# Squares of x and of the decay: from ScalarE activations to GpSimd products

## The edit

The square of x (64 tiles) and the square of the decay (32 tiles) leave ScalarE's list and become `tensor_tensor` products of a tile with itself in GpSimd's list. The squares of x stand one slot earlier than before (9 to 12 and 18 to 21 in place of 10 to 13 and 19 to 22), ahead of the casts of the same slot; the square of the decay keeps slot 9 of its job, behind the cast. The waits are the same ones; the square of the decay now signals a semaphore of its own, and the count of ScalarE's decay steps goes from six to five per job.

```diff
--- before.py
+++ after.py
@@ -269,7 +269,7 @@
             s_v = sem("v_product"); s_vt = sem("v_ready")
             s_xg = sem("xg_product"); s_xe = sem("xg_ready")
             s_hb = sem("conv_halo"); s_tap = sem("conv_tap"); s_cv = sem("conv_step"); s_xb = sem("conv_cast")
-            s_g = sem("gate_product"); s_gv = sem("gate_exp"); s_lc = sem("decay_step"); s_w = sem("input_log"); s_ex = sem("input_scale"); s_u = sem("scan_input")
+            s_g = sem("gate_product"); s_gv = sem("gate_exp"); s_lc = sem("decay_step"); s_r2 = sem("decay_squared"); s_w = sem("input_log"); s_ex = sem("input_scale"); s_u = sem("scan_input")
             s_sc = sem("scan_step"); s_in = sem("scan_begin"); s_yp = sem("y_ready"); s_sy = sem("y_squared"); s_yss = sem("y_square_sum")
             s_ryl = sem("y_log"); s_ry = sem("y_rstd"); s_lrn = sem("lru_normed")
             s_ga1 = sem("gelu_square"); s_gd = sem("gelu_poly"); s_gc = [sem("gelu_sig%d" % i) for i in range(3)]; s_gt = sem("gelu_ready")
@@ -567,12 +567,6 @@
 
                 @block.scalar
                 def _(e):
-                    def x_square(n):
-                        e.wait_ge(q_xt[n % 5], 16 * (n // 5 + 1))
-                        if n >= 2:
-                            e.wait_ge(s_ssx, n - 1)
-                        e.activation(out=SQX[n % 2][:], in_=XT[n % 5][:], func=AF.Square).then_inc(s_sqx, 1)
-
                     def x_rstd(g):
                         if g > 0:
                             e.wait_ge(s_ht, 8 * g)
@@ -656,21 +650,16 @@
                             e.wait_ge(s_gv, 4 * j + 2)
                             e.activation(out=r, in_=r, func=AF.Ln, bias=1.0).then_inc(s_lc, 1)
                         elif step == 1:
-                            e.wait_ge(s_lc, 6 * j + 1)
+                            e.wait_ge(s_lc, 5 * j + 1)
                             e.activation(out=r, in_=r, func=AF.Exp, scale=-1.0).then_inc(s_lc, 1)
                         elif step == 2:
-                            e.wait_ge(s_lc, 6 * j + 2)
+                            e.wait_ge(s_lc, 5 * j + 2)
                             e.activation(out=r, in_=r, func=AF.Exp, scale=CL[:, k:k + 1]).then_inc(s_lc, 1)
                         elif step == 3:
                             e.wait_ge(s_gv, 4 * j + 4)
                             e.activation(out=i_, in_=i_, func=AF.Ln, bias=1.0).then_inc(s_lc, 1)
-                        elif step == 4:
-                            if j > 0:
-                                e.wait_ge(s_u, j)
-                            e.wait_ge(s_lc, 6 * j + 3)
-                            e.activation(out=TMP[:], in_=r, func=AF.Square).then_inc(s_lc, 1)
                         else:
-                            e.wait_ge(s_lc, 6 * j + 5)
+                            e.wait_ge(s_r2, j + 1)
                             e.activation(out=TMP[:], in_=TMP[:], func=AF.Ln, scale=-1.0, bias=1.0).then_inc(s_lc, 1)
 
                     def input_scale(j):
@@ -693,8 +682,6 @@
                         e.wait_ge(s_ryl, P + 1)
                         e.activation(out=RBY[:, 0:n], in_=RBY[:, 0:n], func=AF.Exp, scale=-0.5).then_inc(s_ry, 1)
 
-                    for n in range(4):
-                        x_square(n)
                     x_rstd(0)
                     for T in range(TEND):
                         w, t = T // 32, T % 32
@@ -715,12 +702,8 @@
                                 xg_out(w, 0, "G", t - 16)
                             else:
                                 xg_out(w, 1, "X", t - 28)
-                            if 10 <= t <= 10 + 3:
-                                x_square(8 * w + 4 + t - 10)
                             if t == 14:
                                 x_rstd(2 * w + 1)
-                            if w < 7 and 19 <= t <= 19 + 3:
-                                x_square(8 * w + 8 + t - 19)
                             if w < 7 and t == 25:
                                 x_rstd(2 * w + 2)
                         for k in range(4):
@@ -730,7 +713,7 @@
                             j = lru_job(T, 3 + q)
                             if j is not None:
                                 gate_exp(j, q)
-                        for off, step in ((5, 0), (6, 1), (8, 2), (8, 3), (9, 4), (10, 5)):
+                        for off, step in ((5, 0), (6, 1), (8, 2), (8, 3), (10, 5)):
                             j = lru_job(T, off)
                             if j is not None:
                                 decay(j, step)
@@ -829,7 +812,7 @@
                             e.scalar_tensor_tensor(out=XC[:, k, :, :], in0=XR[:, k, :, jj:jj + 512], scalar=CW[:, k, jj:jj + 1], in1=XC[:, k, :, :], op0=ALU.mult, op1=ALU.add).then_inc(s_cv, 1)
 
                     def input_log(j):
-                        e.wait_ge(s_lc, 6 * j + 6)
+                        e.wait_ge(s_lc, 5 * j + 5)
                         e.scalar_tensor_tensor(out=TMP[:], in0=TMP[:], scalar=0.5, in1=I[j % 2][:], op0=ALU.mult, op1=ALU.subtract).then_inc(s_w, 1)
 
                     def scans(j, part):
@@ -988,15 +971,33 @@
 
                 @block.gpsimd
                 def _(e):
+                    def x_square(n):
+                        e.wait_ge(q_xt[n % 5], 16 * (n // 5 + 1))
+                        if n >= 2:
+                            e.wait_ge(s_ssx, n - 1)
+                        e.tensor_tensor(out=SQX[n % 2][:], in0=XT[n % 5][:], in1=XT[n % 5][:], op=ALU.mult).then_inc(s_sqx, 1)
+
+                    def decay_square(j):
+                        if j > 0:
+                            e.wait_ge(s_u, j)
+                        e.wait_ge(s_lc, 5 * j + 3)
+                        e.tensor_tensor(out=TMP[:], in0=R[j % 2][:], in1=R[j % 2][:], op=ALU.mult).then_inc(s_r2, 1)
+
                     def gelu_out(w, p):
                         gi = 4 * w + p
                         n = 512 if w < 8 else NH
                         e.wait_ge(s_gc[2], gi + 1)
                         e.tensor_tensor(out=GG[p][:, 0:n], in0=GG[p][:, 0:n], in1=TG[p % 2][:, 0:n], op=ALU.mult).then_inc(s_gt, 1)
 
+                    for n in range(4):
+                        x_square(n)
                     e.wait_ge(s_zero, 3)
                     for T in range(TEND):
                         w, t = T // 32, T % 32
+                        if w < 8 and 9 <= t <= 9 + 3:
+                            x_square(8 * w + 4 + t - 9)
+                        if w < 7 and 18 <= t <= 18 + 3:
+                            x_square(8 * w + 8 + t - 18)
                         for s in range(2):
                             j = lru_job(T, 2 + s)
                             if j is not None:
@@ -1005,6 +1006,9 @@
                                     e.wait_ge(s_g, 4 * (j - 1))
                                 e.wait_ge(s_cv, 12 * P + 3 * k + 3)
                                 e.tensor_copy(XCb[j % 2][:, s, :], XC[:, k, s, :]).then_inc(s_xb, 1)
+                        j = lru_job(T, 9)
+                        if j is not None:
+                            decay_square(j)
                         j = lru_job(T, 11)
                         if j is not None:
                             e.wait_ge(s_ex, j + 1)
```

## The program it belongs to

```python
h = rmsnorm(x, norm1_g[l]) * (1.0 + sc1) + sh1          # mean of x*x over 1024 channels
z = h @ w_in[l]
q, k, v, xr, gr = jnp.split(z, [...], axis=-1)
...
def rg_lru(xb, w_a, b_a, w_x, b_x, lam):
    r = jax.nn.sigmoid(jnp.einsum('bshi,hij->bshj', xh, w_a).reshape(B, S, LRU_WIDTH) + b_a)
    i = jax.nn.sigmoid(jnp.einsum('bshi,hij->bshj', xh, w_x).reshape(B, S, LRU_WIDTH) + b_x)
    log_a = -LRU_C * r.astype(jnp.float32) * jax.nn.softplus(-lam.astype(jnp.float32))
    a = jnp.exp(log_a)
    u = jnp.sqrt(-jnp.expm1(2.0 * log_a)) * (i * xb).astype(jnp.float32)   # sqrt(1 - a*a)
    _, h = lax.associative_scan(combine, (a, u), axis=1)
```

## The kernel as it stood

| | |
|---|---|
| median of three runs | 3318.38 us |
| profiled execution, and its span | 3321.49 us, 3320.0 us |
| cores in it | 3302.8 to 3320.0 us |
| TensorE, VectorE, ScalarE, GpSimd busy | 88%, 55%, 68%, 9% |
| GpSimd product of 128x1024 (line 1011) | 32 times, 2.77 us on average |
| GpSimd cast of 128x512 (line 1007) | 64 times, 0.85 us on average |
| GpSimd product of 128x512 (line 995) | 32 times, 1.53 us on average |

### Profiler output for the unedited kernel

One profiled execution on the slowest core, in us unless ns is written; L12 is line 12 of the kernel. 1 busy time (PEld: TensorE's weight loads), 2 busy tenths in 40 slices (PEclk: granted clock), 3 DMA queues, 4 the chain that ended last, 5 costly groups with the idle time before them and its releaser, 6 DMA issues. The chain is left out here.

```text
span 3320.0 us, 47100 instructions; the slowest of 8 cores (3302.8 to 3320.0 us)
## 1 busy us (share of the span) xinstructions
PE 2926.8 (88%) x14778; PEld 1317.8 (40%) x14778; DVE 1836.9 (55%) x3003; ACT 2257.9 (68%) x2989; POOL 292.7 (9%) x314
## 2 busy tenths in 40 slices
PE   7897778788851899999999999967799999999999
PEld 7343333333320343444434434323334444444444
DVE  1268778877875332324324323236596776577665
ACT  0478878887874799999999999846443343344332
POOL 0012212221222000000000000000010110011000
PEclk9888888888875899999999999979799999999999
DMA  8333233323311513304313110079531111110111
GB/s 242 121 102 118 88 115 110 115 86 120 110 40 44 113 40 74 89 25 97 73 41 90 36 21 10 7 212 303 192 127 64 42 42 45 57 43 29 64 36 61
DMA packets 267896, 285.82 MB, mean 86 GB/s; under 512 B 88814, under 2 KB 177230, under 8 KB 266390
## 3 DMA queue, kind: packets, MB, share of 16 engines
q1 hardware_dynamic: 267654, 282.80, 28.9%
HBM read 196.65 MB, written 86.09 MB: 85 GB/s over the span
## 5 line engine op out<-in xcount | busy, mean ns | idle before, releaser
L1180 ACT ACTIVATE PP<-SB 128x1024 bf16<-128x1024 f32 x1096 | 1016.4, 1188 | 39.3 <-PE SB L1135 24.7
L1135 PE MATMUL SB<-QX,KX 96*128 96x512 bf16 x2176 | 655.2, 380 | 18.9 <-DMA QX<-NS_s 9.7
L1163 PE MATMUL OB<-PP,VX 128*128 128x512 bf16 x2176 | 647.3, 378 | 7.5 <-DVE OE L1203 7.5
L1505 PE MATMUL PU<-HX,WUP 128*128 128x512 bf16 x2816 | 621.7, 380 | 7.5 <-DVE AC L1613 6.8
L1550 ACT ACTIVATE AC<-PU,FCB,FCW 128x512 f32<-128x512 f32 x352 | 254.4, 773 | 491.1 <-PE PU L1505 491.1
L1505 PEld LDWEIGHTS PU<-HX,WUP 128*128 128x128 bf16 x2816 | 274.8, 98 | 344.9 <-issue 17.9
L1203 DVE COPY OE<-OB 128x512 f32<-128x512 f32 (+1 forms) x72 | 45.3, 629 | 625.7 <-PE OB L1160 625.2
L1610 DVE SCALAR_TENSOR_TENSOR AC<-PU,FCW,AC 128x511 f32<-128x511 f32 x352 | 248.6, 746 | 251.7 <-ACT AC L1550 244.4
L1135 PEld LDWEIGHTS SB<-QX,KX 96*128 96x128 bf16 x2176 | 211.4, 97 | 266.5 <-issue 22.9
L1517 PE MATMUL PY<-AR,WDN 128*128 128x512 bf16 x1408 | 313.5, 379 | 1.7 <-DVE AR L1566 1.5
L1163 PEld LDWEIGHTS OB<-PP,VX 128*128 128x128 bf16 x2176 | 157.3, 96 | 338.3 <-issue 311.7
(11 more groups left out here) (176 smaller groups left out, 3205.9 us busy)
## 6 DMA issues: line engine op xcount, KB each, us to landing
XT<-xT SPq DMA_DIRECT2D x64, 512.0 KB, 6.5
WS<-w_up SPq DMA_DIRECT2D x88, 256.0 KB, 3.3
WAP<-w_ada SPq DMA_DIRECT2D x64, 256.0 KB, 3.3
X<-xT SPq DMA_DIRECT2D x64, 256.0 KB, 5.0
X_s<-X SPq DMA_DIRECT2D x8, 2048.0 KB, 10.8
XP<-X_s SPq DMA_DIRECT2D x64, 256.0 KB, 2.7
out<-XP SPq DMA_DIRECT2D x64, 256.0 KB, 2.0
XP<-w_down SPq DMA_DIRECT2D x44, 256.0 KB, 3.0
```

What stands on the lines that cost most here:

```text
L1135: mm = e.matmul(s_[:, t, :], lhsT=kx[0:96, k0:k0 + 128], rhs=qx[0:96, c * 512:(c + 1) * 512], start=True, stop=not own0)
L1163: mm = e.matmul(ob[:], lhsT=vx[:, 2 * b + t, :], rhs=p_[:, t, :], start=first and t == 0, stop=False)
L1180: e.activation(out=PP[n % 3][:], in_=SB[n % 3][:], func=AF.Exp, scale=0.125)._wait_ge(s_qk, n + 1).then_inc(s_ep, 1)
L1505: mm = e.matmul(PU[i % 3][:, s, :], lhsT=WUP[:, kc, s * 2816 + m * 128:s * 2816 + (m + 1) * 128], rhs=HX[c % 2][:, kc, :], start=kc == 0, ...
```

## Expected

In the projection no engine was taken as full; ScalarE, VectorE and TensorE hand work on in order, so the limit changes hands. -55 + 45 + 20 + 15 gave +25 us, rounded up to 3350 us, range 3285 to 3430.

## Measured

Change in run time: +1.8%.

The changed kernel took 3380.76 us in its profiled execution, 3321.49 us before. The ratio of the two kernels is 1.0184, with a 95% interval of 1.0134 to 1.0234: 1.8% slower, 61 us. It is slower for certain; whether by more than 2% is open.

The account below looks back on a forecast made before the run.

Parts of the forecast that it names:

- Mutual slowing: In the projection, VectorE and GpSimd slow each other where they overlap; about 45 us of loss.
- VectorE's loss: In the projection, some 70 us over 260 us of GpSimd work, 9 per window, 5 or 6 where it ends the waits.
- The rate of 0.56 us for each us of overlap: Three convolution taps on VectorE: 4.05 us alone, 5.97 us with GpSimd working for some 3.4 us of them.
- ScalarE's relief: In the projection, 100 us leave ScalarE; if half to two thirds lies on the path, 50 to 65 us gained.
- GpSimd's order: The cast for the gate product stands behind a square waiting for x: 3 us in each of seven windows, 20 us.
- runs nearly solid in slots 10 to 17: ScalarE within a projection window, before VectorE's normalised tiles end the wait at slot 20; busy 109 of 130 us.
- Squares that take longer inside the chain: Between x and the normalised tiles, squares take 1.7 us longer on GpSimd: 10 to 20 us, summed as 15.

## Looking back

### Why the prediction was right in sign and range, and where it missed

**The outcome and its main cause.** The kernel became 1.8% slower (3318 us to about 3380 us), where about 1% slower was forecast (3350 us, range 3285 to 3430; the terms gave 3343, rounded up). The time went to VectorE. It has the same instructions as before, but while GpSimd multiplies, its instructions with two SBUF inputs and its multiplications by a column wait; its busy time rose from 1836.9 to 1944.3 us, and in one window of the projection from 89.6 of 111.0 us to 106.2 of 119.6 us. The proof is a kernel in which nothing was moved and only 184 GpSimd products of 128x512 were added that nobody waits for: it lost 1.5%, 50 us. Letting each of the 96 squares multiply 16 columns in place of 1024, with all their waits kept, gave back the whole loss and more (0.4% faster than before); adding the same idle products to that kernel brought 1.9% back.

**Mutual slowing: right, and too small.** The forecast counted 45 us. The two measurements of it with the idle products give 50 us (added to the kernel before) and 62 us (1.0143 / 0.9956 = 1.0188 of 3318 us, added to the kernel with squares of 16 columns, where ScalarE is relieved). Two steps of that term were mis-sized. The first is VectorE's loss, put at 70 us for 260 us of GpSimd, "half of them beside operations that suffer": VectorE lost 107 us for 212 us of added GpSimd time. The rate of 0.56 us for each us of overlap, from one group of convolution steps that lost 1.9 us, was itself too high, as it left out a GpSimd cast that ran beside the last 1.1 us of them; over 4.5 us of overlap it is 0.43. The second is the share of VectorE's loss that reaches the kernel's time, put at 45 of 70 us: with the idle products it was 50 of 71 and 62 of 75 us.

**ScalarE's relief, and GpSimd's order.** The forecast gave back 50 to 65 us of the 100 us that ScalarE is spared. It said too that the cast for a gate product would move behind a square that waits for x, and counted 20 us, so about 35 us of gain for the two together. The runs measure the two only together. The kernel with squares of 16 columns has all the relief and the new waits, and is 15 us faster than before, with VectorE still busy 19 us longer than before. With the idle products in both, the kernel with the short squares is 3 us faster than the one that leaves the squares on ScalarE (1.0143 against 1.0151), with VectorE busy 23 us longer (1930.3 against 1907.7 us). Each figure thus carries some slowing. If these 19 and 23 us cost 0.7 to 0.8 of themselves, as VectorE's loss to the idle products did, the net gain without any slowing is 19 to 31 us; this is an estimate. So the net gain was overrated, but by less than the slowing was underrated. The reading behind it, that ScalarE "runs nearly solid in slots 10 to 17", took a full engine for a limiting one: each of the three engines was idle for a fifth of the time (a window is 111 us, and the 130 us that were read are somewhat more than one, which changes no share).

The wait came, larger than forecast: TensorE waited 66.8 us for the casts, up to 9.5 us at once, 22.0 us before. Taking it away brought nothing. With the squares behind the casts that wait fell to 18.5 us, and the ratio was 1.0194 against 1.0184; waits for VectorE's HT tiles (49.0 us against 9.0 us) and for transfers of weights (43.3 against 21.9 us) took its place. With squares of 16 columns the wait was still 58.8 us in the fastest kernel of all. No run has ScalarE's relief without any square on GpSimd, so it stays open whether the relief was worth little, or somewhat more and the waits took a part of it.

**Squares that take longer inside the chain.** 15 us were forecast. What remains between the changed kernel (1.0184) and the one with squares of 16 columns and the idle products (1.0143) is 0.4%, 13 us, with intervals that overlap. VectorE is busy 14 us longer in the changed kernel (1944.3 against 1930.3 us), which could fill that by itself. So this part stays unmeasured.

**The sum.** -55 + 45 + 20 + 15 stood for a net of 25 us. Going from the kernel before to the changed one in steps, the runs show -15 us (ScalarE's relief, the new waits and short squares), +62 us (GpSimd's idle products), and a rest of 13 us; or +50 us (the idle products first), -3 us, and the same rest. Both add up to 60 us because they are differences of the same runs. Told by VectorE's loss instead, the 107 us at 0.7 to 0.8 of themselves are 75 to 89 us of slowing, less 19 to 31 us of net gain (both estimates): 44 to 70 us, and 61 were measured. In either account the slowing was put too low and the gain too high. Both errors lie on the same side, and the total stayed in the range because the range reaches 80 us above the forecast, not because the terms were right.

### What to carry to other kernels

Price work that moves to GpSimd at VectorE's expense, not at GpSimd's idle time. If VectorE is busy for most of the stage with two-input SBUF operations, count a third to three quarters of a us of VectorE for each us of GpSimd (0.31 to 0.74 in the kernels here), and ask whether VectorE has that room. A queue that the trace names as the longest wait of TensorE may only stand in front of another: take the wait away before believing in it. Engines at 80 to 82% each are tied together: the kernel that took 100 us from one came out 15 us ahead, with the waits that came with it, while 71 to 75 us more on another cost 50 to 62 us.

### What the hardware showed that was not expected

- A GpSimd product of a 128x1024 f32 tile with itself took 1.89 us undisturbed, against 1.04 us for ScalarE's square. Beside VectorE's convolutions it took 2.87 us.
- Three convolution steps, 4.05 us alone and 5.97 us beside one GpSimd product and the start of a cast, took 7.41 us with two GpSimd products beside them in the changed kernel:

```profile
560.78 7.41 DVE L812 SCALAR_TENSOR_TENSOR XC<-XR,CW,XC 128x1024 f32<-128x1024 f32 x3
...
561.35 2.92 POOL L1015 TENSOR_TENSOR XC<-XC,TMP 128x1024 f32<-128x1024 f32 x1 [2.54 <-ACT TMP L667]
...
564.23 2.87 POOL L978 TENSOR_TENSOR SQX<-XT 128x1024 bf16<-128x1024 f32 x1
```

  Undisturbed, the steps take 4.05 us and the two products 2.35 and 1.89 us, 8.3 us in all. Together they took 7.4 us: where such instructions meet, the two engines do hardly more than one.
- The blocking goes both ways. A GpSimd product of 16 columns took 0.21 us in half of the cases and up to 1.23 us in others, 0.58 us on average (squares of x; shortest, median, longest in ns):

```profile
L978 POOL TENSOR_TENSOR SQX<-XT x64: 210/216/1233, 80.2 to 880.9; 128x16 bf16<-128x16 f32 x64
```

  The work of 16 columns is the same each time, so the mean is for the most part waiting.
